# The streams' out projection taken by quarters of its sum, and the last pair of the convolution networks taken by halves

### What does this kernel compute?

```python
def merge_branches(z_glu, z_gate, o_m, o_g, p):
    ...
    merged = gates[:, :, 0] * br_conv + gates[:, :, 1] * br_mla + gates[:, :, 2] * br_gqa
    return merged @ p['w_out']

def conv_ffn(h, p):
    u = depthwise_conv(h @ p['w_up'], p['ffn_dw_w'], p['ffn_dw_b'])   # 3 taps along the sequence
    a, g = jnp.split(u, 2, axis=-1)
    return (jax.nn.silu(g) * a) @ p['w_down']

# per layer, D = 1024, sequence 256, D_FF = 2816:
x = x + g1 * merge_branches(glu, gate, o_m, o_g, p)
x = x + g2 * conv_ffn(modulate(rms_norm_2(x, g_norm2[layer]), sh2, sc2), p)
# the same for the context in the first layer, before it is dropped
```

### What was edited?

In the out projection PE no longer waits for all banks of the branches, but for the one bank it writes next; the four banks are taken in the rotation of the branches (so DVE reads them there). In the first bank the sum over k goes by quarters: k 0 to 3 of the upper half, k 0 to 3 of the lower half, then two k at a time in both halves as the quarters come. In the last pair of a convolution network DVE takes the four blocks of taps one after the other, and for each half of the up side does taps, product, split and that half of the last down tile's low weight part; PE waits for the second half's activation by a semaphore of its own. DVE does the third and fourth half-tile of the following stream earlier, one ahead of the residual adds and one in their middle. One semaphore (`side_in`) now serves two earlier ones, whose waits are left out here.

```diff
@@ PE, down
                         if r not in begun:
                             arrived(t, i, r)
                             begun.append(r)
+                            if last and not plain and r == 1:
+                                pe.wait_ge(s["last_act"], n - MOD_FFNS + 1)
...
@@ PE, stream
-                pe.wait_ge(s["mm_evac"], mm_n[0])
-                for p in range(4):
+                assert mm_n[0] == t["mm"] + MM_STREAM
+
+                def out_product(p, m, k, block, opens):
+
+                    high, low = block[0:2]
+                    xh, xl = [v[:, k, :] for v in branch_parts]
+                    into = ps[:, (mm_n[0] + p) % 4, m * S:(m + 1) * S]
+                    return three(into, ((high, xh), (high, xl), (low, xh)), opens, m == k == 0, k == KT - 1)
+
+
+                pe.wait_ge(s["mm_evac"], mm_n[0] - 3)
+                upper = [split_block() for _ in range(KT)]
+                pe.wait_ge(s["part_low"], 7 * n + 5)
+                for k in range(4):
+                    out_product(0, 0, k, upper[k], upper[k][2])
+                lower = [split_block() for _ in range(KT)]
+                for k in range(4):
+                    out_product(0, 1, k, lower[k], False)
+                for q in (2, 3):
+                    pe.wait_ge(s["part_low"], 7 * n + 4 + q)
+                    for k in (2 * q, 2 * q + 1):
+                        mm = out_product(0, 0, k, upper[k], False)
+                    if q == 3:
+
+                        mm.then_inc(s["half_used"], 1)
+                    for k in (2 * q, 2 * q + 1):
+                        mm = out_product(0, 1, k, lower[k], False)
+                mm.then_inc(s["proj_ready"], 1)
+                for p in range(1, 4):
+                    pe.wait_ge(s["mm_evac"], mm_n[0] - 3 + p)
                     for m in range(2):
                         for k in range(KT):
-                            if p == m == 0 and k % 2 == 0:
-                                pe.wait_ge(s["part_low"], 7 * n + 4 + k // 2)
-                            high, low, opens = split_block()
-                            xh, xl = [v[:, k, :] for v in branch_parts]
-                            mm = three(ps[:, p, m * S:(m + 1) * S], ((high, xh), (high, xl), (low, xh)), opens, k == 0, k == KT - 1)
+                            block = split_block()
+                            mm = out_product(p, m, k, block, block[2])
                     mm.then_inc(s["proj_ready"], 1)
...
@@ DVE, stream_low_parts
                 shifted_low(t["layer"], t["cond"], 0, stream_high, stream_low, "stream_h_high", t["i"] + 1, "stream_h_low")
+                lows(t, 3)
...
@@ DVE, conv_ffn
-                step(FPAIRS - 1, 0, 0, FTILES - 2)
+
+                def last_step():
+
+                    j = FPAIRS - 1
+
+                    def channel(q):
+                        f, src = (22 if q < 2 else 0) + 2 * j + q % 2, lambda tap: gp[0][:, q, tap:tap + S]
+                        link(ts(tc[0][:, q, :], src(0), col(f + w_at), col(f + b_at), ALU.mult, ALU.add))
+                        link(stt(out=tc[0][:, q, :], in0=src(1), scalar=col(f + w_at + 44), in1=tc[0][:, q, :], op0=ALU.mult, op1=ALU.add))
+                        stt(out=tc[0][:, q, :], in0=src(2), scalar=col(f + w_at + 88), in1=tc[0][:, q, :], op0=ALU.mult, op1=ALU.add)\
+                            .then_inc(s["conv_done"], 1)
+
+                    dve.wait_ge(s["gate_used"], base + j + 1)
+                    channel(0)
+                    channel(1)
+                    low(FTILES - 2)
+                    dve.wait_ge(s["up_used"], at + j + 1)
+                    for r in range(2):
+                        channel(2 + r)
+                        cols = slice(r * S, (r + 1) * S)
+                        high, rest = [act_parts[:, 0, part, cols] for part in range(2)]
+                        if r == 0:
+                            dve.wait_ge(s["silu_ready"], at + j + 1)
+                        dve.wait_ge(s["conv_done"], 4 * (at + j) + 3 + r)
+                        link(tt(act[:, 0, r, :], tc[0][:, 2 + r, :], silu_g[:, 0, cols], ALU.mult))
+                        if r == 0:
+                            dve.wait_ge(s["down_done"], base + j - 1)
+                        link(nc.vector.tensor_copy(high, act[:, 0, r, :]))
+                        stt(out=rest, in0=act[:, 0, r, :], scalar=1.0, in1=high, op0=ALU.mult, op1=ALU.subtract)\
+                            .then_inc(s["last_act" if r else "act_ready"], 1)
+                        low(FTILES - 1, halves=(r,))
+
+                last_step()
                 if ahead:
                     stream_low_parts(ahead)
                 for m in range(KT):
...
+                    if ahead and m == 4:
+                        lows(ahead, 4)
...
@@ DVE, stream
-                        ins = stt(out=xb, in0=ps[:, p, m * S:(m + 1) * S], scalar=mod[l][:, 16 + 2 * p + m, t["cond"]:t["cond"] + 1], in1=xb,
+                        ins = stt(out=xb, in0=ps[:, (mm + MM_STREAM + p) % 4, m * S:(m + 1) * S], scalar=mod[l][:, 16 + 2 * p + m, t["cond"]:t["cond"] + 1], in1=xb,
```

More of the change, by code:

```diff
@@ L412, in build @@
         NAMES = """freed const_loaded x_loaded gate_scaled normed_high normed_low squares_added zero_set act_step dve_step pool_step
-            sq_ready ss_ready std_ready h_ready x_ready gate_ready up_ready gate_used act_ready down_done bank_done h_scaled
-            mm_ready mm_evac proj_ready bias_in bias_mm bias_row bias_out bias_ready flip_ready flip_used
+            sq_ready ss_ready std_ready h_ready x_ready gate_ready up_ready gate_used act_ready last_act down_done bank_done h_scaled
+            mm_ready mm_evac proj_ready side_in bias_mm bias_row bias_out bias_ready flip_ready flip_used
             v_ready v_evac qk_sq qk_normed merged_high merged_low sb_z sb_abs sb_log sb_sp sb_neg sb_cum sb_arg sb_w sb_o merged_ready
@@ L419, in build @@
             gn_sum gn_mean gn_sq bonus_gated y_ready
-            ctx_in c_ready cond_in cond_ready mod_used mod_done w_high w_low h_high h_low half_high half_low half_used stream_h_high stream_h_low up_used conv_done silu_ready in_sq in_ss in_std in_normed glu_gated glu_in glu_sum glu_sq glu_ss glu_std glu_norm part_high part_low branch_sum
+            c_ready cond_in cond_ready mod_used mod_done w_high w_low h_high h_low half_high half_low half_used stream_h_high stream_h_low up_used conv_done silu_ready in_sq in_ss in_std in_normed glu_gated glu_in glu_sum glu_sq glu_ss glu_std glu_norm part_high part_low branch_sum
             mq_sq mq_ss q_summed mk_sq mk_ss mk_std mk_normed rot_m_done rot_used roped at_s at_max at_e at_p at_t at_pt at_o""".split()
@@ L461, in ffn @@
                     pool.wait_ge(s["y_ready"], 1)
-                    pool.dma_start(cx.rearrange("p k t -> p (k t)"), d["ctx"]).then_inc(s["ctx_in"], 16)
-                    pool.dma_start(rope, d["rope"]).then_inc(s["ctx_in"], 16)
+                    pool.dma_start(cx.rearrange("p k t -> p (k t)"), d["ctx"]).then_inc(s["side_in"], 16)
+                    pool.dma_start(rope, d["rope"]).then_inc(s["side_in"], 16)
                 if n:
@@ L475, in _ @@
             pool.wait_ge(s["x_ready"], QUARTERS)
[L476 to L479, removed]
+            pool.dma_start(rel, d["rel_bias"]).then_inc(s["side_in"], 16)
+            pool.dma_start(one_hot, d["one_hot"]).then_inc(s["side_in"], 16)
+            pool.dma_start(dmask, d["dmask"]).then_inc(s["side_in"], 16)
+            pool.dma_start(sbc, d["sbc"]).then_inc(s["side_in"], 16)
             pool.wait_ge(s["bias_row"], 1)
@@ L739, in distance_bias @@
             def distance_bias():
-                pe.wait_ge(s["bias_in"], 64)
+                pe.wait_ge(s["side_in"], 64)
                 pe.matmul(ps[0:DIL_HEADS, 7, 0:TOEP], rel, one_hot, start=True, stop=True).then_inc(s["bias_mm"], 1)
@@ L1557, in norm @@
                 norm_root(n, 4, 0)
-            needs = lambda t: (s[t["ready"]], t["need"]) if t["need"] else (s["ctx_in"], 32)
+            needs = lambda t: (s[t["ready"]], t["need"]) if t["need"] else (s["side_in"], 96)
             def stream_high_parts(t):
@@ L2174, in ahead_scale @@
                 if t["i"] == 0:
-                    dve.wait_ge(s["ctx_in"], 32)
+                    dve.wait_ge(s["side_in"], 96)
                 dve.wait_ge(s["std_ready"], NORMS[t["i"]] + 1)
@@ L2312, in distance_bias @@
                 dve.wait_ge(s["bias_mm"], 1)
-                dve.wait_ge(s["bias_in"], 64)
+                dve.wait_ge(s["side_in"], 64)
                 tt(drow[:, 0:TOEP], ps[0:DIL_HEADS, 7, 0:TOEP], dmask, ALU.add).then_inc(s["bias_row"], 1)
```

### Where does the old version spend its time?

The page is one execution under the profiler, slowest core; times in us unless marked ns, Lnnn a source line. Parts: engine busy times, 40 slices in busy tenths (PEclk is TensorE's granted clock), DMA queues, the critical chain, the costliest instruction groups (busy, mean ns, idle before and its releaser), DMA issues.

```text
span 2746.4 us, 51122 instructions
## 1 busy us (share of the span) xinstructions
PE 2689.8 (98%) x20542; PEld 2492.2 (91%) x20542; DVE 2116.2 (77%) x3203; ACT 1291.1 (47%) x1781; POOL 109.6 (4%) x109
## 2 busy tenths in 40 slices
PE   8999999999999999999999999999999999999999
PEld 8998799999888989999969999986899989859998
DVE  7985589899755648984977877599777777987777
ACT  5345553443532315344565444546554464464543
POOL 0000000000013310000000000000000000000000
PEclk9999999999999999999999999999999999999999
DMA  6754267667331016764414554431344544304444
GB/s 268 277 228 154 92 257 273 236 253 279 142 138 62 1 71 230 275 229 169 154 62 154 184 181 173 165 140 47 110 168 183 183 154 144 148 16 154 156 183 152
DMA packets 61231, 456.21 MB, mean 166 GB/s; under 512 B 6841, under 2 KB 6865, under 8 KB 8737
## 3 DMA queue, kind: packets, MB, share of 16 engines
q1 hardware_dynamic: 54432, 395.83, 39.2%
q0 software_dynamic: 6656, 58.35, 5.3%
HBM read 453.09 MB, written 1.07 MB: 165 GB/s over the span
## 4 chain that ended last, share of the span: by engine, by line
PE 84%; DVE 8%; ACT 3%; DMA 3%; issue 1%; DVEq 0%; SPq 0%; ACTq 0%
PE ps L760 18%; PE ps L601 14%; PE ps L602 14%; PE ps L603 14%; PE ps L1041 3%; DMA ring<-in_weights 3%; PE ps L1438 3%; DVE half_parts L2324 1%; PE ps L1445 1%; ACT arena L2049 1%; PE ps L1297 1%; PE ps L1131 1%; PE ps L1124 1%; PE ps L544 1%; DVE w_parts L2120 1%
## 5 line engine op out<-in xcount | busy, mean ns | idle before, releaser
L1585 ACT ACTIVATE w_parts<-ring 128x1024 fp32r<-128x1024 f32 x462 | 462.9, 1051 | 410.2 <-PE ps L601 310.8
L2120 DVE SCALAR_TENSOR_TENSOR w_parts<-ring,w_parts 128x1024 fp32r<-128x1024 f32 x462 | 544.3, 1219 | 54.8 <-ACT w_parts L1585 54.6
L760 PE MATMUL ps<-stream_high,half_parts 128*128 128x256 f32 x2224 | 427.0, 288 | 2.1 <-DVE half_parts L2324 2.1
L2324 DVE SCALAR_TENSOR_TENSOR half_parts<-ring,half_parts 128x1024 fp32r<-128x1024 f32 x225 | 271.8, 1213 | 145.3 <-ACT half_parts L1672 144.7
L760 PEld LDWEIGHTS ps<-stream_high,half_parts 128*128 128x128 f32 x2224 | 351.9, 190 | 7.5 <-issue 6.7
L601 PE MATMUL ps<-act_parts,w_parts 128*128 128x256 f32 x1232 | 347.0, 282 | 5.6 <-DVE act_parts L2120 4.0
L601 PE MATMUL ps<-h_parts,w_parts 128*128 128x256 f32 x1200 | 341.5, 285 | 8.4 <-DVE w_parts L2120 8.4
L602 PE MATMUL ps<-act_parts,w_parts 128*128 128x256 f32 x1232 | 348.1, 283 | 0.0
L603 PE MATMUL ps<-act_parts,w_parts 128*128 128x256 f32 x1232 | 347.9, 282 | 0.0
L602 PE MATMUL ps<-h_parts,w_parts 128*128 128x256 f32 x1200 | 340.3, 284 | 0.0
L603 PE MATMUL ps<-h_parts,w_parts 128*128 128x256 f32 x1200 | 340.1, 283 | 0.0
(11 more groups left out here) (456 smaller groups left out, 5182.3 us busy)
## 6 DMA issues: line engine op xcount, KB each, us to landing
ring<-in_weights SPq DMA_DIRECT2D x374, 1024.0 KB, 4.8
arena<-in_mod_weights POOLq DMA_DIRECT2D x32, 1536.0 KB, 8.2
arena<-in_cond POOLq DMA_DIRECT2D x8, 512.0 KB, 6.3
arena<-toeplitz_rows POOLq DMA_DIRECT2D x1, 1536.0 KB, 12.2
x<-in_x SPq DMA_DIRECT2D x1, 1024.0 KB, 4.8
arena<-in_ctx POOLq DMA_DIRECT2D x1, 1024.0 KB, 5.6
out<-x SPq DMA_DIRECT2D x1, 1024.0 KB, 3.9
const<-in_const SPq DMA_DIRECT2D x1, 975.0 KB, 11.3
```

The lines of the kernel that those rows point to most:

```text
L760: mm = pe.matmul(into, stationary, moving, start=start and n == 0, stop=stop and n == 2, skip_group_check=True)
L1585: a(w_parts[:, to, 0, cols], ring[:, at, cols], ACT.Copy).then_inc(s["w_high"], 1)
L2120: return stt(out=out, in0=whole, scalar=1.0, in1=high, op0=ALU.mult, op1=ALU.subtract)
L2324: stt(out=half_parts[:, u % 3, 1, :], in0=ring[:, (t["tile"] + tile) % RING, half * HALF:(half + 1) * HALF], scalar=1.0, in1=half_parts[:, ...
```

### How fast was the old version?

| | before |
|---|---|
| median of 3 runs | 2751.03 us |
| lowest to highest | 2749.18 to 2754.38 us |
| the profiled execution: time, span | 2748.28 us, 2746.4 us |
| granted PE clock, share of full speed | 0.997 |
| PE busy | 2689.8 us (98%) |
| DVE busy | 2116.2 us (77%) |
| ACT busy | 1291.1 us (47%) |
| chain that ended last, by engine | PE 84%, DVE 8%, ACT 3%, DMA 3% |

### What happened to the run time?

New time over old: 0.9965, so close to no change.

| | before | after |
|---|---|---|
| median of 7 runs | 2749.18 us | 2739.55 us |
| lowest to highest | 2746.16 to 2754.38 us | 2735.83 to 2742.61 us |
| ratio, 95% interval | | 0.9965, 0.9955 to 0.9974 |
| the profiled execution: time, span | 2748.28, 2746.4 us | 2737.53, 2735.7 us |
| granted PE clock, share of full speed | 0.997 | 0.998 |

The account below looks back on a forecast made before the run. TensorE, busy 98% of the span, was taken as the bound, so only its idle time could be won: 2751.0 - 8.1 (4.1 and 4.0) = 2742.9 us, put at 2743.5 for small remaining waits; range 2740 to 2748.5 us.

Parts of the forecast that it names:

- Which waits go: Streams' stretch: TensorE's two gaps, three times each, 4.1 us before the out projection and 4.0 us before networks' last down product.
- What a gap is worth: Both gaps: only TensorE's own idle time can be won, 3 x 1.37 = 4.1 us and 3 x 1.35 = 4.0 us.
- The reserve and the base: Whole kernel: 2751.0 us less 8.1 gives 2742.9 us; some tenths may stay as small waits, so 2743.5 us.
- Quarters in both halves are what pays at the projection: Out projection, first bank: 24 products last 2.9 us, covering the third quarter's low part with 0.2 us margin; 4.1 us gained.
- The halves of the last pair: Networks' last pair: first half takes about 3.6 us, second some 3.5 us, ready 1697.8, wanted 1698.6; 4.0 us gained.
- The danger named: Two streams: VectorE waits behind half-tiles, delaying residual adds and low parts, 2 x 5.6 us lost, 2754 us; slower 0.04.

### Why was the prediction wrong in size and right in place?

The main cause of the measured outcome: TensorE no longer stops six times in the streams, three times for 1.37 us ahead of an out projection and three times for 1.35 us ahead of a network's last down tile, and each stop had cost 1.5 to 1.6 us. The touched stretches became 9.2 us shorter in the trace (in the second stream 35.90 to 34.38 us from the last branch to the norm, and 193.65 to 192.06 us from the first gate product to the last down product), and the kernel 9.6 us faster (7.1 to 12.4), 2749.18 to 2739.55 us.

- **Which waits go: right.** Both waits have left the list of TensorE's waits, and no new one came. With the out projection's part alone the three waits ahead of the last down tiles stayed at 4.0 us in all, and with the networks' part alone the three at the projections stayed at 4.1 us: each part removes its own, and in the stretches they add up (4.0 and 5.0 us against 9.2).
- **What a gap is worth: the step that failed.** The forecast held that only TensorE's idle time can be won, and took the idle times shown, 3 x 1.37 + 3 x 1.35 = 8.1 us, as the whole price of the stops; the runs showed 9.2 us. A matmul's record is 0.28 us long while the next one starts 0.12 us later, so the idle time, counted from a record's end, leaves out 0.16 us of each stop; behind the stop at the last down tile the first matmul also held up its follower by 0.11 us more than usual. Measured: 1.5 us for each projection of the second and last stream, 1.6 us for each network, 9.2 us in all with the first stream's 1.3 us. The Trainium skill's page "TensorE: Matmul & The Clock Gate" (section "Step-by-step: what each phase is for") says that the draining of one matmul overlaps the filling by the next, and the trace agrees: 0.28 us long, 0.12 us apart.
- **The reserve and the base.** The forecast of 2743.5 us kept 0.6 us for small waits that might remain; the 9.2 us already hold what remained, so that reserve was not needed. And it started from 2751.03 us, the median of three runs, where seven runs gave 2749.18 us. Base 1.9, reserve 0.6 and the price of the gaps 1.1 us are 3.6 of the 3.95 us missed; the low bound of 2740.0 us was passed by 0.45 us. So the largest piece is the luck of three runs: the same range laid around a base of 2749.18 us would have held the measured time. The times alone don't tell 8.1 from 9.2 us, as both lie in the interval; that the gaps were priced too low is known from the traces.
- **Quarters in both halves are what pays at the projection: right, with less room than was worked out.** The third quarter was to be ready 0.2 us before TensorE wants it; the trace shows its low part ending at about 1977.1 us, as TensorE comes to want it. The lost margin is the same misreading: the 24 products were counted from the end of the last record (1979.0 us), and the next product was due 0.12 us behind its start, at 1978.84. With single bank waits alone and the old order within the bank, the kernel measured 2749.56 against 2748.85 us: TensorE started sooner and stood 1.28 us for that low part instead.
- **The halves of the last pair: right, again with less room.** The halves took 3.9 and 3.8 us from taps to weight lows, where 3.6 and 3.5 were estimated. The three taps of one block now wait for each other (0.41, 0.48 and 0.48 us, 1.45 us from first start to last end), where before those of two blocks, interleaved, took 2.33 us, 1.17 a block; whether that is the whole difference is not shown. The second half was complete at 1695.30 us and wanted at 1695.45, a margin of 0.15 us where 0.8 was worked out (from 1697.8 us, though 1690.61 + 3.6 + 3.5 is 1697.7, and with the products again counted from a record's end, 1695.70, and not from the start due at 1695.54). Moving the whole activation ahead of the low weights, without halves, brought 0.87 us per network and left a wait of 0.50 us for the low weights.
- **The danger named, VectorE standing behind half-tiles of weights that TensorE must release: it fell.** It was the other way round: with the following stream's third and fourth half-tile left behind the residual adds, TensorE waited 0.98 us for the third at the opening of each of the two following streams, and the opening to that product took 6.83 instead of 5.68 us. The earlier half-tiles are a needed part of the change, worth 2.3 us.
- **Not foreseen: a wait at the norm behind the first stream's projection.** That projection won 1.34 us where the others won 1.5. The chain that ended last, after the change, at the end of that projection (start, us, what):

```profile
1488.89 6.09 DMA ring<-in_weights
...
1495.06 2.01 ACT w_parts L1612 x2
1497.07 0.53 ACT arena L1576
...
1497.64 0.48 PE ps L544
```

A weight tile lands at 1494.98 us; ScalarE splits it (L1612) ahead of the squares (L1576) that the norm's product (L544) waits for. TensorE waits 0.54 us there, against 0.37 us before, and 0.88 us in the run with the projection's part alone. That the earlier projection lengthens this wait is not shown: it is 0.16 to 0.37 us in the three traces with the old projection, but 0.70 us with single bank waits alone, where the projection ends no earlier.

- **TensorE's busy share says little here.** It is 97.9% before and 98.2% after, though 10.7 us went from the span. The Trainium skill's page "Perfetto Trace Analysis" (section "Identifying the Most-Contended Engine") says that the busy share of matmuls is no good measure of how near a kernel is to its limit, as they are pipelined; the trace agrees, 2689.8 to 2687.7 us of busy time for the same 20542 matmuls.

### What carries over to other kernels?

Price a stop of TensorE by the distance between the starts of the products on its two sides, less the usual distance, not by the idle time between records: here 1.53 us for 1.37. Ask, before a wait is loosened, which wait stands behind it and what the engine can do in the meantime; here only products of the other half of the bank made the loosened wait worth anything. And when a chain on the helping engine is cut into pieces to reach TensorE sooner, look at what that engine does next: two microseconds of the gain hung on two moved half-tiles. The Trainium skill's page "PSUM — Partial Sum Buffer" (section "The four PSUM rules", the consequences for accumulation groups) says that two sums open at once in the same partitions of one bank must not both begin with the clearing flag; the change opens only the first half with it, and no run here shows what the other would do.

### What did the runs show that was not expected?

Stretches that no kernel here changes are not of one length. From a network's last down product to the next stream's last branch six of the seven traces have either 263.0 or 264.5 us in the second stream, and either 296.1 or 297.4 to 297.6 us in the last. The heads' products begin at the same distances up to the last heads, and the paths part there. TensorE before, in the second stream:

```profile
1932.76 1.93 PE L1460 MATMUL ps<-arena 128*64 128x256 f32 x8
1934.62 1.88 PE L1445 MATMUL ps<-const,arena 128*128 128x128 f32 x8
```

The same products in the trace of the out projection's part alone:

```profile
1931.97 1.08 PE L1460 MATMUL ps<-arena 128*64 128x256 f32 x8
1933.08 1.09 PE L1445 MATMUL ps<-const,arena 128*128 128x128 f32 x8
```

The difference is TensorE's clock. From 1932.9 to 1936.3 us the granted clock before is 0.50 of full speed, the lower of its two levels (1.2 and 2.4 GHz); in the other trace it is 1.00 from 1932.0 to 1935.2 us. All seven longer stretches have such a dip, which costs 1.35 to 1.5 us, and none of the shorter ones has; the traces before and after have it in both streams, the one of the projection's part alone in neither. Ahead of these heads TensorE has waited 1.9 us for VectorE in every trace, with a dip or without, so what decides is not shown. The seventh trace, with the half-tiles late, has no dip, and 264.19 and 297.14 us: 1.2 and 1.05 us more than the other stretches without one, so the 2.3 us of its openings do reach the next stream's last branch.

The run times go with the granted clock too: the 29 executions of the kernel before reach from 2742.95 us at a mean of 0.999 to 2754.07 us at 0.995, so a part's median can be 2 us off the sum of its stretches: the projection's part measured 6.0 us (3.6 to 8.5) by its ratio, where its stretches hold 4.0. A straight line through these and the runs of the change and of four of the other kernels, with one slope for all (2.2 us for each 0.001 of clock) and a level for each kernel, is an estimate of what each is worth at the same clock: 9.4 us for the whole change, 4.2 for the projection's part, 5.5 for the networks' part, nothing for the single waits (0.7 us slower), and 7.3 for the change with the half-tiles late, each to some 0.7 us. The stretches hold 9.2, 4.0, 5.0, -0.3 and 6.6 us, so the two parts add up in the times as well.
